# Turning token rows back with four-column-group matmuls, with function sets loaded ahead, in a two-layer streaming encoder step on eight cores

## The edit

The turns of layer 1 become, for each block, four matmuls with 32 stationary columns each and the identity as moving side, one in each column group; three sums of squares of layer 1 (v, ffn1, ple1) are spread over the column groups likewise. Small ScalarE activations on constants (load_set) stand ahead of three square roots of layer 1 (v, ffn1, ple1), ahead of the GELU of layer 1 and of the SiLU of both layers. The last four blocks of the gate are finished as two pairs, with one sigmoid, one product and one sum each. The list of projections and search steps of layer 0 has a new order. VectorE turns the first index queries earlier, and the turn of the extra query rows moves ahead within attention.

```diff
@@ -122,12 +122,12 @@
 ORDER += [("score", 0), ("k", 1), ("begin k", 2), ("head", 0), ("head", 1), ("step", 0), ("head", 2), ("head", 3), ("k", 2)]
-ORDER += [("step", 1), ("head", 4), ("head", 5), ("so", 0), ("k", 3), ("step", 2), ("head", 6), ("head", 7), ("rk", 0), ("q", 0)]
-ORDER += [("step", 3), ("sk", 0), ("rk", 1), ("q", 1), ("step", 4), ("q", 2), ("rq", 0), ("step", 5), ("q", 3), ("step", 6)]
-ORDER += [("q", 4), ("rq", 1), ("bk", 0), ("step", 7), ("q", 5), ("bk", 1), ("q", 6), ("step", 8), ("rq", 2), ("q", 7), ("begin v", 0)]
-ORDER += [("step", 9), ("rq", 3), ("v", 0), ("step", 10), ("begin v", 1), ("v", 1), ("sq", 0), ("step", 11), ("begin v", 2)]
-ORDER += [("v", 2), ("step", 12), ("logits", 0), ("begin v", 3), ("step", 13), ("v", 3), ("logits", 1), ("v", 4)]
-ORDER += [("step", 14), ("logits", 2), ("vc", 0)]
+ORDER += [("step", 1), ("head", 4), ("head", 5), ("so", 0), ("begin k", 3), ("step", 2), ("head", 6), ("head", 7), ("k", 3), ("rk", 0)]
+ORDER += [("step", 3), ("q", 0), ("sk", 0), ("step", 4), ("rk", 1), ("q", 1), ("rq", 0), ("step", 5), ("q", 2), ("q", 3), ("step", 6)]
+ORDER += [("q", 4), ("rq", 1), ("bk", 0), ("step", 7), ("q", 5), ("bk", 1), ("rq", 2), ("step", 8), ("q", 6), ("q", 7)]
+ORDER += [("step", 9), ("rq", 3), ("v", 0), ("step", 10), ("v", 1), ("sq", 0), ("step", 11), ("begin v", 2)]
+ORDER += [("v", 2), ("logits", 0), ("step", 12), ("begin v", 3), ("logits", 1), ("step", 13), ("v", 3), ("v", 4)]
+ORDER += [("step", 14), ("vc", 0), ("logits", 2)]
 STEP_KINDS = ("norm", "first", "spread", "old", "rows", "oldscore", "score", "head", "step", "begin k", "begin v", "logits")
...
@@ -208,7 +208,7 @@
 GU_FIRST = 4
-OUT_ORDER = [[0, 1, 2, 3, 4, 5, 6, 7], [0, 1, 2, 3, 4, 6, 5, 7]]
+OUT_ORDER = [[0, 1, 2, 3, 4, 5, 6, 7], [0, 1, 2, 3]]
...
@@ -217,7 +217,7 @@
     tail = BLOCKS[BLOCKS.index(("go", 0)):BLOCKS.index(("gt", 1, 0))]
-    return head + mid + tail + [("gt", 1, n) for n in OUT_ORDER[1]]
+    return head + mid + tail + [("gt", 1, n) for n in (0, 1, 2, 3, 4, 5)]
...
@@ -254,7 +254,7 @@
 ROW_BANKS = {"s": 4, "x": 7}
-OUT_BANKS = [(6 - i % 2,) for i in range(H - 1)] + [(6,), (7,), (0,)]
+OUT_BANKS = [(6 - i % 2,) for i in range(H - 1)] + [(7,), (6,), (0,)]
...
@@ -397,6 +397,8 @@
         sum_lanes = sb("sum_lanes", [P, P // 2])
+        set_of = sb("set_of", [P, 8])
+        last_gate = sb("last_gate", [P, 2, 2, T1 - HALO])
         v1 = sb("v1", [P, KC, P])
...
@@ -487,8 +489,8 @@
         freed, n_freed = sem("freed"), counts(freed_order())
-        blank_lanes, made_sum_lanes = sem("blank_lanes"), sem("made_sum_lanes")
-        x_final, n_x_final = sem("x_final"), counts([(s, n) for s in ("ffn0", "mix1", "ffn1") for n in range(KC)] + [("out", n) for n in OUT_ORDER[1]])
+        blank_lanes, last_sigmoid = sem("blank_lanes"), sem("last_sigmoid")
+        x_final, n_x_final = sem("x_final"), counts([(s, n) for s in ("ffn0", "mix1", "ffn1") for n in range(KC)] + [("out", n) for n in (0, 1, 2, 3, 4, 5)])
         op_keys = [(s, n) for s in ("ffn0", "ple0", "mix1", "gu", "ffn1", "ple1") for n in range(KC)]
...
@@ -713,10 +715,13 @@
                     sp.dma_start(sbias[:, :, :], sbias_in).then_inc(s_spat, 16)
-            for n in OUT_ORDER[1]:
+            for n in range(4):
                 sp.wait_ge(x_final, n_x_final["out", n])
                 sp.dma_start(yT_out[:, n, :], x1[:, n, :]).then_inc(s_y, 16)
-            sp.wait_ge(s_y, 16 * KC)
+            for n in (4, 5):
+                sp.wait_ge(x_final, n_x_final["out", n])
+                sp.dma_start(yT_out[:, n:n + 3:2, :], x1[:, n:n + 3:2, :]).then_inc(s_y, 16)
+            sp.wait_ge(s_y, 16 * 6)
...
@@ -913,9 +918,9 @@
-            def embed(i):
-
-                for l in range(2):
+            def embed(i, layers=(0, 1)):
+
+                for l in layers:
                     w = weight(UNIT["pj", l])
...
@@ -1028,11 +1033,13 @@
                     embed(LATE[0]).then_inc(late_proj, 1)
+                    pe.wait_ge(out_taken, n_out_taken[H - 1])
+                    turn_rows("x")
                 if i:
                     weigh(i - 1)
-            turn_rows("x")
-            embed(LATE[1]).then_inc(late_proj, 1)
+            embed(LATE[1], (0,))
             turn_rows("s")
+            embed(LATE[1], (1,)).then_inc(late_proj, 1)
...
@@ -1049,6 +1056,7 @@
             waiting = []
+            quarters = [slice(ROWS * g, ROWS * g + ROWS) for g in range(GROUPS)]
...
@@ -1067,10 +1075,12 @@
                     rows, to = by_token[:, PIECES.index(piece) % 2, P * h:P * h + P], psum[:, TURNED_BANKS[q % 2][h], P * r:P * r + P]
-                    if split_round(q, r):
-                        pe.matmul(to[:, 0:P // 2], rows, sum_lanes[:, :], start=True, stop=True).then_inc(token_turned, 1)
-                    else:
-                        pe.transpose(to, rows, ident).then_inc(token_turned, 1)
+                    for few in quarters:
+                        if split_round(q, r):
+                            last = pe.matmul(to[few, 0:P // 2], rows[:, few], sum_lanes[:, :], start=True, stop=True)
+                        else:
+                            last = pe.matmul(to[few, :], rows[:, few], ident, start=True, stop=True)
+                    last.then_inc(token_turned, 1)
...
@@ -1111,6 +1121,13 @@
+            def stats_in_lanes(norm, width):
+
+                pe.wait_ge(summed, n_summed[norm, KC - 1])
+                for few in quarters:
+                    last = pe.matmul(psum[few, 7, 0:width], ones[:, 0:ROWS], square_sum[:, 0:width], start=True, stop=True)
+                last.then_inc(row_sum, 1)
+
             def stats(norm, width):
...
@@ -1122,7 +1139,8 @@
                 o = psum[:, 6 + n % 2, 0:256]
-                pe.transpose(o[:, 0:P], vT[:, n, HALO:HALO + CH], ident)
+                for few in quarters:
+                    pe.matmul(o[few, 0:P], vT[:, n, HALO + few.start:HALO + few.stop], ident, start=True, stop=True)
                 pe.transpose(o[0:VT, P:2 * P], vT[:, n, HALO + CH:T0], ident).then_inc(v_turned, 1)
...
@@ -1187,8 +1205,7 @@
             x_gu = lambda k: xg1[:, k, :]
-            team_round(0, 0, x_gu, operand("gu"))
-            stats("v", T0)
+            team_round(0, 0, x_gu, operand("gu"), lambda k: stats_in_lanes("v", T0) if k == 4 else None)
             team_round(0, 1, x_gu, None, values_in_second)
...
@@ -1208,8 +1225,8 @@
                     team_round(q, r, x_gu, operand("ffn1") if first and r == 0 else None,
-                               (lambda k: stats("ffn1", T1) if k == 1 else None) if first and r == 1 else None,
-                               turn_at=2 if first or split_round(q, r) else 4)
+                               (lambda k: stats_in_lanes("ffn1", T1) if k == 1 else None) if first and r == 1 else None,
+                               turn_at=1 if first and r == 0 else 2 if first or split_round(q, r) else 4)
             q, k0 = NQ - 2, 0
...
@@ -1236,7 +1253,7 @@
                 team_round(NQ - 1, r, lambda k: xg_ple[1][:, k, :], operand("ple1") if r == 0 else None,
-                           (lambda k: stats("ple1", T1) if k == 1 else None) if r == 1 else None, turn_at=2)
+                           (lambda k: stats_in_lanes("ple1", T1) if k == 1 else None) if r == 1 else None, turn_at=1 if r == 0 else 2)
             turn_waiting()
...
@@ -1421,6 +1438,10 @@
+            def load_set(at_, function):
+
+                act.activation(set_of[:, at_:at_ + 1], ones[:, 0:1], function)
+
             def root(norm, width):
...
@@ -1460,8 +1481,10 @@
+                    load_set(0, ACT.Sqrt)
+                    root("v", T0)
+                    load_set(1, ACT.Gelu_apprx_tanh)
                     copy_tokens(0, 0)
-                    root("v", T0)
                     for n in range(3):
...
@@ -1486,8 +1509,10 @@
                         square_of("ffn1", n, x1)
+                    load_set(2, ACT.Sqrt)
                     copy_tokens(UP_TEAMS[0], 0)
                 root(f"ffn{l}", T)
+                load_set(3 + l, ACT.Silu)
                 if l == 0:
...
@@ -1530,19 +1555,23 @@
                 if l:
+                    load_set(5, ACT.Sqrt)
                     copy_tokens(NQ - 1, 0)
...
                         copy_tokens(NQ - 1, 1)
-                    if l and at_ in (4, 6):
-                        copy_tokens(NQ - 1, 2, (at_ // 2 - 2,))
                     act.wait_ge(freed, n_freed["gt", l, n])
...
                         square_of("mix1", n - 1, x0)
+                for h in range(2 if l else 0):
+
+                    copy_tokens(NQ - 1, 2, (h,))
+                    act.wait_ge(freed, n_freed["gt", 1, 4 + h])
+                    act.activation(last_gate[:, h, :, :], last_gate[:, h, :, :], ACT.Sigmoid).then_inc(last_sigmoid, 1)
                 if l == 0:
...
@@ -1619,14 +1648,14 @@
             dve.wait_ge(cleared, 1)
+            dve.wait_ge(s_rope_qi, 32)
+            turn_index_queries(0)
```

(16 more changed lines are left out.)

## The program it belongs to

```python
def gmlp_mixer(h, w_in, v_g, w_s, b_s, w_out):
    z = jax.nn.gelu(h @ w_in)
    u = z[..., :D_GM]
    v = rms_norm(z[..., D_GM:], v_g)
    ...
    mixed = jnp.einsum('gts,bnsgd->bntgd', ws, vb) + b_s[:, :Tc].T[None, None, :, :, None]
    s = u * mixed.reshape(B, T, D_GM)
    return s @ w_out, v

def conv_ffn(h, past, w_up, conv_w, conv_b, w_down):
    a = h @ w_up
    full = jnp.concatenate([past, a], axis=1)
    c = conv_b
    for j in range(CONV_W):
        c = c + conv_w[j] * full[:, j:j + T]
    g = c[..., :D_FF]
    up = c[..., D_FF:]
    return (jax.nn.silu(g) * up) @ w_down, full[:, T:]

def ple_add(h, p, g, w_gate, w_proj):
    return h + jax.nn.sigmoid(rms_norm(h, g) @ w_gate) * (p @ w_proj)
```

## The kernel as it stood

| What | Value |
|---|---|
| time, three executions | 480.42, 501.39 and 502.95 us (median 501.39) |
| the profiled execution: time | 481.02 us |
| the profiled execution: span of its slowest core | 479.1 us |
| spans of the eight cores | 476.7 to 479.1 us |
| granted PE clock, mean over each core | 0.994 to 1.000 |
| busy, slowest core | PE 462.4 us (97%), DVE 234.3, ACT 172.7, POOL 88.2 |
| the chain that ended last | PE 83%, DVE 10%, ACT 2%, DMA 2% |
| DMA | 115.99 MB, mean 242 GB/s |

### One profiled run, no edit

The page is one execution under the profiler, slowest core; times in us unless marked ns, Lnnn a source line. Parts: engine busy times, 40 slices in busy tenths (PEclk is TensorE's granted clock), DMA queues, the critical chain, the costliest instruction groups (busy, mean ns, idle before and its releaser), DMA issues.

```text
span 479.1 us, 11614 instructions; the slowest of 8 cores (476.7 to 479.1 us)
## 1 busy us (share of the span) xinstructions
PE 462.4 (97%) x4648; PEld 369.9 (77%) x4648; DVE 234.3 (49%) x833; ACT 172.7 (36%) x476; POOL 88.2 (18%) x300
## 2 busy tenths in 40 slices
PE   7999997999999999999999999999899999999996
PEld 7894686885769999999999999998364555555544
DVE  0735879998822255555554000461332566663014
ACT  2532434325541432222221111674425544441043
POOL 3030054611000321111111011143002111111020
PEclk9899999999999999999999999999999999999999
DMA  7999307515974997776768899877568999996701
GB/s 207 322 334 286 129 1 263 178 45 153 325 272 129 308 363 270 260 252 241 244 237 265 276 305 354 269 260 263 183 232 265 310 317 343 332 347 246 265 2 32
DMA packets 20541, 115.99 MB, mean 242 GB/s; under 512 B 3956, under 2 KB 4836, under 8 KB 9606
## 3 DMA queue, kind: packets, MB, share of 16 engines
q1 hardware_dynamic: 19846, 113.74, 70.7%
q0 software_dynamic: 496, 1.46, 0.9%
q10 hardware_dynamic: 144, 0.03, 0.1%
HBM read 113.42 MB, written 1.81 MB: 241 GB/s over the span
## 4 chain that ended last, share of the span: by engine, by line
PE 83%; DVE 10%; ACT 2%; DMA 2%; issue 1%; SPq 0%; DVEq 0%; ACTq 0%
PE psum L1048 29%; PE psum L1083 17%; PE psum L1169 9%; PE psum L1226 6%; PE psum L752 3%; DVE bias_s L1665 2%; PE psum L1073 2%; DMA ring<-in_weights 2%; PE psum L771 2%; PE psum L776 2%; DVE score_m L1656 2%; DVE best L1652 1%; PE psum L921 1%; PE psum L851 1%; PE psum L780 1%
## 5 line engine op out<-in xcount | busy, mean ns | idle before, releaser
L1048 PE MATMUL psum<-xg,ring 128*128 128x148 f32 (+1 forms) x832 | 105.6, 289 | 0.1
L1048 PEld LDWEIGHTS psum<-xg,ring 128*128 128x128 f32 x832 | 104.8, 190 | 0.4 <-ACT xg L1415 0.3
L1083 PE MATMUL psum<-ring,xg 128*32 128x256 f32 x1248 | 74.0, 381 | 0.3 <-ACT xg L1415 0.3
L1083 PEld LDWEIGHTS psum<-ring,xg 128*32 128x32 f32 x1248 | 37.2, 109 | 28.1 <-issue 4.9
L1501 ACT ACTIVATE conv<-conv_in,convw 128x148 f32<-128x148 f32 (+1 forms) x88 | 37.3, 473 | 28.5 <-DVE conv_in L1916 28.3
L1915 DVE TENSOR_TENSOR conv_in<-psum,inv 128x132 f32<-128x132 f32 (+1 forms) x88 | 22.6, 258 | 47.4 <-PE psum L1048 33.2
L1169 PE MATMUL psum<-hidden,ring 128*128 128x146 f32 x352 | 44.0, 287 | 0.0
L1169 PEld LDWEIGHTS psum<-hidden,ring 128*128 128x128 f32 x352 | 43.9, 189 | 0.0
L1506 ACT ACTIVATE silu<-conv 128x148 f32<-128x148 f32 (+1 forms) x44 | 13.1, 298 | 69.7 <-DVE conv L1925 69.7
L1948 DVE TENSOR_TENSOR x<-psum,x 128x146 f32<-128x146 f32 (+1 forms) x16 | 4.0, 273 | 63.7 <-PE psum L1169 37.6
L2060 POOL TENSOR_TENSOR square_sum<-square_sum,square 128x148 f32<-128x148 f32 (+1 forms) x42 | 19.0, 452 | 68.9 <-ACT square L1422 67.5
(11 more groups left out here) (332 smaller groups left out, 680.7 us busy)
## 6 DMA issues: line engine op xcount, KB each, us to landing
ring<-in_weights SPq DMA_DIRECT2D x84, 1024.0 KB, 7.1
ring<-in_weights SPq DMA_DIRECT2D x16, 896.0 KB, 6.5
xk<-in_xk SPq DMA_DIRECT2D x4, 528.0 KB, 10.9
ring<-in_weights SPq DMA_DIRECT2D x4, 512.0 KB, 16.1
key_b<-in_key SPq DMA_DIRECT2D x1, 1024.0 KB, 13.8
val_b<-in_val SPq DMA_DIRECT2D x1, 1024.0 KB, 15.6
x<-in_x SPq DMA_DIRECT2D x2, 296.0 KB, 14.1
ring<-in_weights SPq DMA_DIRECT2D x1, 544.0 KB, 9.2
```

The costliest lines, as they stand in the source:

```text
L1048: last = pe.matmul(bank(key, width), w_of[k], x_of(k), start=(k == 0), stop=(k == n - 1))
L1083: last = pe.matmul(out[ROWS * lane:ROWS * lane + ROWS], x_of(kk)[:, ROWS * j:ROWS * j + ROWS], w_of(i, kk)[:, P * hs[0]:P * hs[-1] + P], s ...
```

## Timing with the edit

The edit cost 0.56% of the run time.

The changed kernel took 484.38 us in the median of 8 executions (482.71 to 485.31), the kernel before 481.59 us in the median of 6 (480.42 to 482.53). The ratio is 1.0056, 95% interval 1.0042 to 1.0071: a little slower, not 1.5% faster. Some executions of several kernels here (two of the kernel before among them, near 502 us) ran with the cores of a die at a lower granted clock, and all times and ratios that follow leave these out.

A forecast was written before the change was run, and what follows sets the result against it. PE was taken to bound the kernel nearly everywhere; terms 1.7 + 0.8 + 1.5 + 2.3 + 0.5 + 0.6 = 7.4 us off 481.02 us gave 473.6 us, range 468 to 497 us.

The forecast's parts named there:

- The turns: Layer 1 token turns: a four-group pair at 0.44 us replaces 0.50 us with switch; 28 pairs save 1.7 us.
- The size of the pair itself: New turned pair in layer 1: 16 records of half the columns, without a switch, estimated at 0.44 us.
- The forecast of how it could end slower: Layer 1 identity matmuls take 0.70 us a pair, costing 5.6 us; new order gains nothing; 483 us.
- Three sums of squares spread over the column groups: Layer 1 sums of squares done in lanes: may save 0.8 us together.
- The wait of 1.5 us for vT: Layer 1, PE waiting behind the table load ahead of the square root of v: all 1.5 us expected back.
- PE's waits for the search counts: Layer 0, PE waits 3.0 us for counts of the search: the new order was taken to save 2.3 us.
- its wait for attended: PE's wait of 0.9 us for attended: 0.5 us of it was taken as saved.
- The end: Closing string of small DVE operations: two pairs in place of four single blocks save 0.6 us.

## Looking back

### Why the prediction was wrong

The prediction was 473.6 us, from 481.02 us of the profiled execution; the kernel took 484.38 us, 0.56% slower than before. The main cause: the four-group turns make PE use up its instructions faster than they are brought in while the weights stream. A pair of turned blocks went from 4 instructions (matmul records and weight loads) to 32. Instructions come in packets of 256. With the new turns a packet lasts 6.2 us, where under this traffic the next was 6.5 to 8.1 us away (median 7.2), and PE stood still with its data and its buffers ready: 2.4 to 6.2 us on a core. With the token turns alone put back to transposes the kernel took 477.0 us (ratio 0.992 to before); with these turns alone added to the old kernel it took 488.7 us (ratio 1.0164); with the weight traffic of up, down and gate of layer 1 cut to an eighth the changed kernel took 474.89 us and no core stopped.

Point by point:

- The turns, forecast to save 1.7 us, are the step that failed: they cost some 6.5 us (1.0056 against 0.992 of about 481 us). The prediction multiplied records by their time and took TensorE's rate as given by its columns. The size of the pair itself was right: it took the 0.44 us that was estimated, and the switch of 0.14 us vanished. With the weight traffic cut, the stage of the go and up blocks took 76.2 us against 77.4 with transposes under full traffic, about what was forecast for its 18 pairs. What was missing is a term for the supply of instructions. The prediction saw that the pair grows from 2 matmul records to 16 but drew nothing from it.
- The forecast of how it could end slower (four-group pairs of 0.70 us through their weight loads, 483 us) met the time by chance and not by its cause. The pairs stayed at 0.44 us, and the idle time stands in the main amid ordinary lane steps.
- Three sums of squares spread over the column groups, 0.8 us forecast, were not tried alone. One spread sum of 84 columns stands in the chain with 0.14 us where it stood with 0.38, so the size fits.
- The wait of 1.5 us for vT, behind the table load ahead of the square root of v, was forecast to go, and it is gone. The stage in which it stood (gu and spatial mix) fell by less, 0.9 us with the new turns and 1.1 us with transposes.
- In layer 0, 2.3 us of PE's waits for the search counts and 0.5 us of its wait for attended were forecast to go: up to the first lane step of layer 1 the kernel gained 2.1 us of the 2.8. PE's wait for the search counts fell by 2.8 us, but a new wait of 1.7 us for the parts of the last values took much of it back, and other small ones came up.
- The end, where the last four gate blocks are finished as two pairs, was forecast to save 0.6 us and gave 0.1. Two pairs have a shorter string of operations (2.33 instead of 2.64 us), but from its end to the end of the span it took 0.2 us longer.
- So all terms but the turns, 5.7 us forecast, gave about 3.8 us (0.8%) where the transposes stayed: too high as well, but the right way.
- The range of 468 to 497 us held the time, but only because it was stretched upward; the direction was wrong. Chances of 0.71 for within 2% and 0.05 for slower by over 2% fit the ratio.

The Trainium skill, page "Runtime: NRT & Kernel Launch", section "Instruction fetch mechanics", says that instructions are refilled in blocks of 16 KiB, 256 instructions, by a DMA queue of the sequencer's own, and that crossing a block is mostly hidden. The packets of 16,384 bytes and 256 instructions to a packet agree with it. That it is hidden holds in the kernel before (132 instructions in 3.96 us); with 160 in 3.89 us while the weights stream it does not, and the measurement decides.

### What to carry to other kernels

Count instructions as well as columns: where matmuls are small and several run at once in column groups, PE can use its instructions up faster than they arrive, as here with 256 in 6.2 us. The sign in this profile was idle time that nothing releases, amid a stream of like matmuls, about one packet's time apart, and different from core to core; compare it with the packets of the instruction queue. A form with fewer instructions can then win even if it switches the array: the transposes, at 0.37 us a pair and 0.14 us of switch, beat the four-group matmuls at 0.44 us by 1.4% (0.992 against 1.0056) and 1.6% (1 against 1.0164) of the whole kernel where nothing else differed. Fewer instructions alone are not enough: full-array matmuls with the identity, 8 instructions a pair, ended nearly all stops but took 0.64 us a pair, and the kernel lost as much (1.005).

### What was not expected of the hardware

- Under weight traffic of 311 GB/s (DMA share 0.95) an instruction packet of 16 KB began 4.2 to 5.5 us after PE had gone on from a stop, where the next stop followed directly; it took 0.9 to 1.4 us, and PE went on 1.0 to 1.5 us after its end. At 48 GB/s the same program of PE never stopped. That packets stand behind weight transfers fits this, but the place in which they wait was not seen.
- In float32 a full-array matmul with the identity took 0.64 us for a pair of 128-column turns, the same product in four column groups 0.44 us, and the transposes 0.37 us.
- A stop costs more than its idle time in the profile: on the slowest core seven stops that show 3.1 us put the lane matmuls back by 5.3 us, measured against the same matmuls with the weight traffic cut.
- A delay that differs from core to core costs more than its mean. With the four-group turns alone added to the old kernel, the spans of the cores grew by 5.6 us on average (477.9 to 483.5 us), but that of the slowest core by 7.9 us (479.0 to 486.9 us), and the cores of one execution lay 6.9 to 9.1 us apart instead of 1.6 to 2.7.
